# Small fp32 matmuls of a decoder layer, divided by 32-partition quadrants of PSUM

### What is the reference?

```python
u, q, k, v, g = jnp.split(h @ w_in_mix, IN_SPLITS, axis=-1)
y_s5, h_re, h_im = s5_scan(u, ...)
y_s5 = jax.nn.gelu(y_s5).astype(x.dtype)
glu_a, glu_b = jnp.split(y_s5 @ s5_w_glu, 2, axis=-1)
s5_out = glu_a * jax.nn.sigmoid(glu_b)
qh = rotary(q..., pos)
kh = rotary(k..., pos) * (RET_DK ** -0.5)
ret, s_new = retention_chunked(qh, kh, vh, s0)
ret_out = jax.nn.silu(g) * head_norm(ret)
x = x + g2 * (jnp.concatenate([s5_out, ret_out], axis=-1) @ w_out_mix)
```

### Which lines change?

Each fp32 matmul of q, g and GLU, with a 128 x 128 weight tile and 128 output rows, becomes four matmuls with 128 x 32 weight tiles. The four go one after the other to rows 0 to 31, 32 to 63, 64 to 95 and 96 to 127 of the same PSUM columns, with the same moving operand. The values summed are the same, and so are the semaphores.

```diff
@@ own_projection (q and g) @@
-                        at = 512 * (k % 4) + P * m
-                        ins = mm(bank[:, OS * m:OS * (m + 1)], buffer(c)[:, at:at + P], nf[:, k], start=(k == 0), stop=(k == DT - 1))
+                        for g in range(4):
+                            at = 512 * (k % 4) + P * m + 32 * g
+                            ins = mm(bank[32 * g:32 * g + 32, OS * m:OS * (m + 1)], buffer(c)[:, at:at + 32], nf[:, k], start=(k == 0), stop=(k == DT - 1))
                 ins.then_inc(own_ready, 1)
@@ GLU @@
                 for m in range(4):
                     for k in range(4):
-                        ins = mm(to[:, OS * m:OS * (m + 1)], w[:, 512 * k + P * m:512 * k + P * (m + 1)], y_o[:, k], start=(k == 0), stop=(k == 3))
+                        for g in range(4):
+                            at = 512 * k + P * m + 32 * g
+                            ins = mm(to[32 * g:32 * g + 32, OS * m:OS * (m + 1)], w[:, at:at + 32], y_o[:, k], start=(k == 0), stop=(k == 3))
                 ins.then_inc(late_done, 1)
```

### Where does the old version spend its time?

How to read it: one execution, slowest core, us unless ns; L and a number is a source line. 1 busy time by engine, 2 the same in 40 slices (tenths; PEclk the granted TensorE clock), 3 DMA queues, 4 the chain that set the end, 5 groups by cost and what they waited for, 6 DMA issues and landing times.

```text
span 693.9 us, 8182 instructions; the slowest of 8 cores (690.6 to 693.9 us)
## 1 busy us (share of the span) xinstructions
PE 643.5 (93%) x3068; PEld 487.0 (70%) x3068; DVE 550.2 (79%) x820; ACT 252.1 (36%) x300; POOL 189.4 (27%) x262
## 2 busy tenths in 40 slices
PE   5799999999999999999999779999969985999994
PEld 0138888888888888888888569777857963666663
DVE  0358988997889899999968755687899577899983
ACT  1345234322221213221321434552310634677762
POOL 0000003999999999980000000000000000000000
PEclk9999999999999999999999889999979996999998
DMA  8994573759456665666654202322631998699940
GB/s 257 338 340 152 193 261 145 243 196 306 172 176 225 231 233 191 233 234 194 219 206 145 84 20 84 121 65 109 197 147 60 273 355 255 214 329 337 341 172 19
DMA packets 20630, 140.03 MB, mean 202 GB/s; under 512 B 2544, under 2 KB 2800, under 8 KB 5488
## 3 DMA queue, kind: packets, MB, share of 16 engines
q1 hardware_dynamic: 20592, 139.52, 59.3%
HBM read 138.61 MB, written 0.90 MB: 201 GB/s over the span
## 4 chain that ended last, share of the span: by engine, by line
PE 86%; DVE 6%; DMA 3%; issue 2%; ACT 2%; SPq 1%; DVEq 0%; ACTq 0%
PE acc L1378 32%; PE acc L1383 17%; PE acc L1537 7%; PE acc L1734 6%; DMA late<-in_ada_pe 3%; PE acc L1737 3%; PE pn L1734 3%; PE acc L1416 2%; PE pn L1537 2%; PE acc L1483 2%; PE acc L1398 1%; PE pn L1737 1%; PE pn L1603 1%; PE acc L1603 1%; PE acc L1667 1%
## 5 line engine op out<-in xcount | busy, mean ns | idle before, releaser
L772 DVE SCALAR_TENSOR_TENSOR pn<-ada,c_row 128x1024 f32<-128x1024 f32 x144 | 182.5, 1267 | 3.2
L1378 PE MATMUL acc<-hl,whi 128*128 128x512 f32 x672 | 164.3, 396 | 0.0
L1378 PEld LDWEIGHTS acc<-hl,whi 128*128 128x128 f32 x672 | 126.6, 188 | 30.9
L494 ACT ACTIVATE whi<-raw 128x2048 fp32r<-128x2048 f32 (+2 forms) x47 | 79.2, 1687 | 57.3 <-DMA raw<-in_down 21.9
L975 DVE TENSOR_TENSOR wlo<-raw,whi 128x2048 fp32r<-128x2048 f32 (+2 forms) x41 | 83.4, 2034 | 16.0 <-ACT whi L494 13.5
L1383 PE MATMUL acc<-hl,wlo 128*128 128x512 f32 x336 | 85.5, 396 | 0.0
L1378 PE MATMUL acc<-hid,whi 128*128 128x512 f32 x308 | 76.4, 404 | 0.0
L1383 PEld LDWEIGHTS acc<-hl,wlo 128*128 128x128 f32 x336 | 63.3, 188 | 15.4
L1378 PEld LDWEIGHTS acc<-hid,whi 128*128 128x128 f32 x308 | 59.3, 193 | 14.4
L494 ACT ACTIVATE hid<-h 128x512 fp32r<-128x512 f32 x22 | 13.9, 632 | 142.5 <-DVE h L999 142.5
L1537 PE MATMUL acc<-whi,hl 128*128 128x512 f32 x128 | 42.6, 415 | 7.2 <-issue 6.3
(11 more groups left out here) (364 smaller groups left out, 1085.6 us busy)
## 6 DMA issues: line engine op xcount, KB each, us to landing
ada<-in_ada SPq DMA_DIRECT2D x36, 1024.0 KB, 6.7
raw<-in_up SPq DMA_DIRECT2D x29, 1024.0 KB, 9.1
raw<-in_down SPq DMA_DIRECT2D x16, 704.0 KB, 7.1
late<-in_up SPq DMA_DIRECT2D x9, 1024.0 KB, 10.2
raw<-in_proj SPq DMA_DIRECT2D x8, 1024.0 KB, 5.5
ada_pe<-in_ada_pe SPq DMA_DIRECT2D x4, 1024.0 KB, 11.7
late<-in_ada_pe SPq DMA_DIRECT2D x4, 1024.0 KB, 27.0
more<-in_up SPq DMA_DIRECT2D x4, 1024.0 KB, 9.4
```

Source lines behind the costliest of these rows:

```text
L494: return fn(out, in_, ACT.Copy, scale=scale)
L772: ins = stt(out=junk, in0=ada[i % 2][:, k], scalar=1.0, in1=c_row[:, c], op0=ALU.mult, op1=ALU.mult, accum_out=mod[:, ADA_DVE[2 * i + k], ...
L1378: mm(bank(n), w_of(whi[c % HI], t), rhs[:, t, part], start=(t == 0 and part == 0), stop=False)
```

### How fast was the old version?

| | |
|---|---|
| time, median of 3 | 696.31 us (695.52 to 697.52) |
| profiled execution, its own time | 695.67 us |
| its span, slowest core (cores: 690.6 to 693.9) | 693.9 us |
| mean granted TensorE clock, by core | 0.964 to 0.969 |
| PE busy | 643.5 us, 93% |
| PE weight loads (PEld) busy | 487.0 us, 70% |
| VectorE (DVE) busy | 550.2 us, 79% |
| ScalarE (ACT) busy | 252.1 us, 36% |
| HBM read | 138.61 MB, 201 GB/s over the span |
| chain that ended last | PE 86%, DVE 6%, DMA 3%, issue 2%, ACT 2% |

### What was predicted before the run?

TensorE was taken as bound by the fixed pitch of small fp32 matmuls. Savings of 2.0 + 1.8 = 3.8 us in g and GLU, less about 0.6, gave -3.2 us: 693.1 us, range 691.3 to 696.8.

### Did it help?

The kernel now needs 1.2% more time.

The kernel with the change takes 704.33 us (median of 4; 703.24 to 707.38) where the kernel before takes 696.07 us beside it (median of 4): ratio 1.0123, 95% interval 1.0087 to 1.0158. It is slower by 1.2%, 8.3 us; 693.1 us had been forecast.

A forecast was written before the change was run, and what follows sets the result against it.

The forecast's parts named there:

- The pitch: In q, g and GLU, 32-row matmuls go every 20.8 ns, 256 in 5.3 us, each stage 1.8 to 2.0 us shorter.
- q is off the path: PE waits 6.32 us between q and v for weights, so q's 1.9 us only lengthen that gap.
- g and GLU are on the path: Their 2.0 + 1.8 = 3.8 us shorten the path to the output projection, less about 0.6 us.
- The fetch of four times as many instructions: In the divided stages, fetching while the DMA engines are busy could give back a microsecond.
- The way to the other side: 128-row weights overlap badly at 33.8 ns; g and GLU lose 1.4 us each, 699.1 us; slower had chance 0.09.

The follow-up runs named there:

- the two kernels whose output weights came late: Whole change with output-weight loads held until g is done: 717.74 us, single execution; whole change with g's blocks spread over v: ratio 1.0103 to the kernel before.

### Why was the prediction wrong?

The main cause of the slowdown is instruction supply. The divided matmuls are short, 17.4 ns each where an undivided one takes 112 ns. They use up a block of instructions in 2.3 us, and TensorE then stops until the next has come: by 3.1 to 5.6 us once in g, and by 2.7 to 3.5 us, on five cores by another 1.0 to 1.9 us, in GLU; per core 7.6 to 9.3 us in g and GLU together. The time from the start of the S5 output, through g, to the end of the transposition of k grew from 9.0 to 12.5 us, and that from GLU to the output projection from 8.9 to 11.5 us, where both would have shrunk.

What shows it:

- The stops lie 128 matmul instructions apart (with their weight loads 256), and move with the instruction stream. With q left undivided, 192 instructions fewer ahead of it, the same g stopped behind its 106th and 234th instruction and no longer behind the 170th, and GLU behind the 166th and no longer the 102nd. Counted from the start of the program in blocks of 128, the stops of a stage have the same place in all kernels (one off in GLU where g was spread over v).
- Of 128 stops in the seven traces of kernels with something divided, 127 ended 0.96 to 1.62 us after a 16 KB packet of the instruction queue had landed.
- Most of their length in g is the wait of that packet among data transfers. With no data moved during g, the same burst stopped by 0.68 us on a core where the packet started 0.24 us after the block before was begun; with full queues it started 3.0 us after, and the stop was 3.07 us. It is not all of every stop: the second stops in GLU, 1.0 to 1.9 us, came with nearly idle DMA engines (share 0.08 or less).
- Spread in groups of 64 among the long matmuls of v, the same narrow matmuls of g never stopped.

The Trainium skill, Advanced Engine Details and Errata, section ISA Cache, states lines of 16 KB with 256 instructions, and only two of them; the trace agrees on 256 instructions, a stop every 128 matmul instructions with their weight loads, and on 16 KB (0.48 MB in 29 packets). Another page of the Trainium skill, Runtime: NRT & Kernel Launch, section Instruction fetch mechanics, has the sequencer fetch the next block while it executes the current one and calls the cost of crossing a block "mostly hidden". The trace agrees where a block lasts long (the undivided g has no stop in it) and differs in the burst, where 3.1 to 5.6 us in g are not hidden; with halves of 64 rows even a block that lasted some 7.5 us among full DMA queues left a stop of 1.95 us. The measurement decides.

Point by point:

- The pitch. Forecast: 20.8 ns, from 63 instructions of the S5 output, so 5.3 us for each stage. Measured: 17.4 ns over g's first 170. This step was right, and even modest: the stage without its stop would be 4.5 us at full clock instead of 7.3.
- q is off the path. Right by the stages: q to S5 output takes 38.3 us before and 37.8 after, though q too stopped, by 3.5 to 4.3 us. The wait before v took that in. One pair of runs does not fit and is not explained: with GLU divided in both and g in neither, the kernel with q divided took 714.6 us and the one with q undivided 711.3.
- g and GLU are on the path. Right, for the loss as it would have been for the gain: the stages between them and behind them hardly changed (7.7 to 8.3 us between them, and 119.7 to 119.3 us from the output projection to the last matmul).
- The fetch of four times as many instructions "could give back a microsecond". This is the step that failed: it was named, put at a microsecond without a working, and left out of the sum. In its place PE stood still for 7.6 to 9.3 us per core in g and GLU. One block lasts 2.3 us in the burst, and the S5 output, from which the pitch was taken, has only 64 such instructions. A run of half a block proves the pitch of the array and nothing about a run of two.
- Idle time is not all. The stop in g let the granted clock fall from 1.00 to 0.50, so the rest of g, 85 instructions, took 3.15 us instead of 1.5; on four of eight cores part of GLU ran at the lower clock too. The forecast had nothing on this.
- The way to the other side was priced at 699.1 us by a pitch of 33.8 ns, matmuls that overlap badly (by the same rows g and GLU would lose 1.35 and 1.5 us, not 1.4 each, which gives 699.2). The time did end on that side, but not by that way: they overlap better than forecast.

That the division itself pays shows where the burst is not faster than the fetch. With halves of 64 rows, 36 ns per instruction and 4.6 us for 128, g never stopped, it took 4.6 us instead of 7.3, and the kernel ran at 0.9932 (0.9891 to 0.9973) of the time before; the stretch from the S5 output to the last matmul fell from 145.1 to 142.2 us. With only g, or g and q, left undivided, GLU still stopped and took 11.8 and 14.1 us instead of 8.9 with what follows it; the first of these kernels ran at 1.0088 of the time before, the second was slower than before by 2.7 us in its median, with no interval.

What stays open: how far ahead of the executing matmul the fetch is asked for; what holds it back for up to 1.9 us when the DMA engines are idle; and how much of the 8.3 us in the median is a slower slowest core. The stage medians account for 6.4 us, and the stops in g differ from core to core by up to 2.5 us. On the other two chips too, times and stages of the higher-clock cores agree only roughly: with g undivided the loss is 5.9 us by the times and 3.0 by the stages, with halves of 64 rows the gain is 4.8 us by the ratio and 2.9 by the stages.

### What carries over to other kernels?

Before small matmuls are divided, count instructions as well as columns: take the pitch, multiply by 128 matmuls (or 256 instructions), and compare with the time from the start of a block to the first instruction of the next one where PE had to wait for it: here 3 to 5 us with nearly idle DMA engines, and 4 to 10 us with busy ones (up to 16 us in the two kernels whose output weights came late). A burst faster than that should be shorter than a block, or be mixed with long matmuls, or be divided less, as with the 64 rows here. In the profile the sign is PE idle with releaser "issue" at the same instruction on every core, and stops 128 matmul instructions apart; and a stage that is moved may have been covering a load, as g covered that of the output weights.

### What did the runs show of the hardware?

- Matmuls with 32 output rows, in turn to the four quadrants, overlap well enough that one instruction goes every 17.4 ns with 80 fp32 columns; with 64 rows it is 36 ns, with 128 rows 112 ns. So the stage costs 256 x 17.4 = 4.5, 128 x 36 = 4.6 or 64 x 112 = 7.2 us: the second division brings nothing over the first, and doubles the instructions.
- An instruction packet takes 0.9 to 1.7 us on its DMA engine (2.1 us in one case of 128), and PE goes on some 1.4 us after it lands. What varies most is when it starts: in g with full queues 3.0 us, on another core 4.7 us, after the block before was begun, with idle ones 0.24 us.
- Work that is off the path by time can still set the path by its length in instructions: with q divided or not, a GLU that is the same in both stopped behind other instructions, once (the 166th) or twice (the 102nd and 230th). Which of the two it is also depends on g.
